# Attention layer of a streaming encoder: two low halves behind the second heads' states, two turned tiles in the states' PSUM banks

## The chip, the cores and the metric

The kernel runs on one core of one Trainium2 chip, in fp32 and fp32r. The metric is the device time of the whole program in microseconds (us), lower is better. TensorE (PE in the views) does the products, VectorE (DVE), ScalarE (ACT) and GpSimd (POOL) the rest; SyncE (SP) issues the loads of weights.

## The reference, cut to what matters

Two layers over 640 frames (512 of a prompt, and 8 streams of 16 new frames), 1024 features. The second layer's mixer is gated linear attention, and the change lies in its core:

```python
def step(s, inp):                       # one chunk of 64 frames, 4 heads, DK=128, DV=256
    qi, ki, vi, bi = inp                # bi: cumulated log decay inside the chunk
    att = where(mask, (qi * exp(bi)) @ (ki * exp(-bi)).T, 0)
    o = (qi * exp(bi)) @ s + att @ vi
    s_new = exp(b_last)[..., None] * s + (ki * exp(b_last - bi)).T @ vi
    return s_new, o
...
o = rms_norm(o, g_onorm)                # per head
y = (o * silu(r)) @ w_out               # r = h @ w_in[r columns]
```

## The kernel before, in words

Activations lie with features on the partitions and the 640 frames in the free dimension, as two halves of 320. The 512 prompt frames are four tiles t = 0 to 3 of 128 frames, which is two chunks of 64 each; the streams are tile 4. Weights come in units of 1024 x 256. A unit is loaded by SP to one of two places of `stage`, ScalarE copies it to its high half `wh` (`hi`, L1856) and VectorE takes the difference to the low half `wl` (`lo`, L1214, 128x2048). Each product is three matmuls, high by high, high by low and low by high. SP loads a unit into a place once the `lo` that last read this place is done (`load`, L517).

The attention's core is an order written out by hand, `CORE` near the top. Each engine walks through this one list and issues what the step asks of it, strictly in this order; there is no planner. The steps are:

- `("ends", h)`: PE turns the keys with decay of head h.
- `("scores", t)`: PE the attention scores (L1075), DVE masks them (L1744).
- `("kv", h, i)`: PE products of keys and values of four streams (L1091), DVE adds them to the streams' states `Ss` (L1793); with i = 1 DVE then norms the head's output.
- `("kvp", t, p)`: the same for the prompt's tile t and the heads 2p and 2p+1: PE L1124, four DVE instructions L1810 on the states `S`. The two chunks of the tile go to bank `KV_BANK` (6) and bank 7. `s_mid` counts the tile's even chunks, `s_done` the odd ones.
- `("out", h)`: PE output of the streams (L1109, L1112). `("o", t)`: PE output of tile t, first attention by values (L1133), then queries by states (L1140), which waits for `s_mid` of the second pair of heads.
- `("norm", t)`: DVE (L1755, L1759) and POOL (L2405) norm tile t.
- `("turn", t, i)`: PE transposes four blocks of normed output to bank `TURN_BANK` (3) (L1166), ACT copies them out (L2234). `TURNS` lists them in order; turn n waits for `o_back` to count n, the copies done.
- `("r", n)`: PE one quarter of a unit of the r columns, 24 matmuls (L1154), to bank 0 or 1; DVE scales it (L1823), ACT takes its SiLU (L2226). The unit n // 4 is `U_R + n // 4`; its `lo` has to be done before.
- `("gate", k)`: DVE (L1834), ACT (L2238) and DVE (L1766) make one of the eight blocks of the output projection's input.

Before a `kv` or `kvp` step PE waits until DVE has emptied the two banks of the step before it of that kind (`kv_free`). In the DVE walk, `lo(U_R + 2)` stands behind the scaling of r 5, `lo(U_R + 3)` behind that of r 9, `lo(U_OUT1)` behind r 12. After the core the output projection follows (L591, units `U_OUT1` on), whose first unit takes the banks 4 to 7 and waits block by block for the gates. A boundary of layers comes next (L2287, L674, L720), then the FFN.

The part of the list that the prediction speaks of:

```python
("scores", 1), ("r", 4), ("kvp", 0, 0), ("r", 5), ("kvp", 0, 1), ("o", 0), ("kvp", 1, 0), ("norm", 0), ...
("kv", 3, 0), ("r", 9), ("kv", 3, 1), ("turn", 1, 0), ("scores", 3), ("turn", 1, 1), ("kvp", 2, 0), ("r", 10),
("kvp", 2, 1), ("o", 2), ("kvp", 3, 0), ("norm", 2), ("r", 11), ("kvp", 3, 1), ("turn", 4, 0), ("o", 3), ...
("turn", 2, 0), ("r", 13), ("turn", 2, 1), ("turn", 3, 0), ("gate", 0), ("gate", 1), ("r", 14), ("turn", 3, 1), ...
```

Of the kernel before, what the change touches and what calls it, by code (L numbers as in the profile page):

```python
# [9 lines left out]
ACT = mybir.ActivationFunctionType  # L10
ALU = mybir.AluOpType

P = 128
# [41 lines left out]
U_R = U_VV + 4  # L55
# [71 lines left out]
def encoder(nc, a):  # L127
    with ExitStack() as ctx:
# [58 lines left out]
        ident = cst[:, 0:P]  # L187
# [36 lines left out]
        qk = at("qk", o_hh, [8, T])  # L224
# [26 lines left out]
        ps = ctx.enter_context(nc.psum_tensor("ps", [P, 8, 512], F32))  # L251
# [50 lines left out]
        att_full, att_done, kv_full, s_done = sem("att_full"), sem("att_done"), sem("kv_full"), sem("s_done")  # L302
# [4 lines left out]
        o_turned, o_back = sem("o_turned"), sem("o_back")  # L307
# [15 lines left out]
        SCORES_BANK, TURN_BANK, O_BANK, KV_BANK = 2, 3, 4, 6  # L323
# [71 lines left out]
        def tile(t):  # L395
            return slice(t * P, (t + 1) * P)

        def state(c):

            return S[(c + 1) % 3]  # L400

        def norm_banks(g):

# [174 lines left out]
        def _(pe):  # L578
# [369 lines left out]
            for u in range(1, 4):  # L948
# [16 lines left out]
                for h in range(2):  # L965
                    last = part(views(u), banks4(u), xh, xl, 1, h, range(KB), KB)
# [191 lines left out]
            def turn_o(t, i):  # L1158

                n = TURNS.index((t, i))  # L1160
                pe.wait_ge(o_normed, max(SO_NORMED) if t == 4 else O_NORMED[t])
                pe.wait_ge(o_normed, SO_NORMED[2 if CORE.index(("out", 2)) < CORE.index(("turn", t, i)) else 0])
                if n:
                    pe.wait_ge(o_back, n)
                for k in range(4):
                    last = pe.transpose(ps[:, TURN_BANK, tile(k)], qk[:, 4 * i + k, tile(t)], ident)  # L1166
                last.then_inc(o_turned, 1)

            for what, *n in CORE:
# [31 lines left out]
        def _(dve):  # L1201
# [8 lines left out]
            def lo(u):  # L1210

                dve.wait_ge(w_hi, u + 1)
                s = u % 2
                dve.tensor_tensor(wl[:, s].rearrange("p k c -> p (k c)"), stage[:, s, :],  # L1214
                                  f32(wh[:, s].rearrange("p k c -> p (k c)")), ALU.subtract).then_inc(w_lo, 1)
# [552 lines left out]
            for what, *n in CORE:  # L1768
                if what == "ends":
                    h, = n  # L1770
                    dve.wait_ge(kt_full, h + 1)
                    for i in range(2):
                        last = dve.tensor_scalar(km[i][:, tile(h)], span(KT_BANK[h])[:, tile(4)], par[:, i:i + 1], None, ALU.mult)
                    last.then_inc(km_done, 1)
                elif what == "scores":
                    t, = n
                    if t == 4:
                        dve.wait_ge(cleared, 3)
                        masked(0, 2, 2)
                        lo(U_R + 1)  # L1780
                    else:
                        if t >= 2:
                            dve.wait_ge(o_full, t - 1)
                        masked(t + 1, t % 2, 1)
                elif what == "kv":
                    h, i = n
                    if i == 0:
                        dve.wait_ge(so_full, h + 1)
                    for q in (2 * i, 2 * i + 1):
                        dve.wait_ge(skv_full, 4 * h + q + 1)  # L1790
                        for odd in range(2):
                            b = 2 * q + odd
                            dve.scalar_tensor_tensor(Ss[:, h % 2, b, :], Ss[:, h % 2, b, :], elast[:, h, STREAMS + b:STREAMS + b + 1],  # L1793
                                                     ps[:, KV_BANK + q % 2, odd * DV:(odd + 1) * DV], ALU.mult, ALU.add).then_inc(ss_done, 1)
                    if i == 1:
                        normed(4, [h])
                elif what == "kvp":
                    t, p = n
                    dve.wait_ge(kv_full, 2 * t + p + 1)
                    if t:  # L1800
                        dve.wait_ge(o_full, t)
                        dve.wait_ge(s_done, 2 * t + p - 1)
                    else:
                        dve.wait_ge(x_spilled, 16 * 2)
                    for odd in range(2):
                        c = 2 * t + odd
                        if odd:
                            dve.wait_ge(s_mid, 2 * t + p + 1)
                        for h in (2 * p, 2 * p + 1):
                            last = dve.scalar_tensor_tensor(state(c + 1)[:, h, :], state(c)[:, h, :], elast[:, h, c:c + 1],  # L1810
                                                            ps[:, KV_BANK + odd, (h % 2) * DV:(h % 2 + 1) * DV], ALU.mult, ALU.add)
                        last.then_inc(s_done if odd else s_mid, 1)
                elif what == "norm":
                    normed(n[0], list(range(HEADS)))
                elif what == "r":
                    i, = n
                    k, h = divmod(i, 2)
                    if i % 4 == 3:
                        dve.wait_ge(w_used, used(U_R + i // 4))
                    else:  # L1820
                        dve.wait_ge(r_full_piece, 3 * (i // 4) + i % 4 + 1)
                    cols = slice(h * HALF, (h + 1) * HALF)
                    dve.tensor_tensor(rg[:, k, cols], ps[:, i % 2, 0:HALF], rs[:, cols], ALU.mult).then_inc(r_scaled, 1)  # L1823
                    if i == 5:
                        lo(U_R + 2)
                    elif i == 9:
                        lo(U_R + 3)
                    elif i == 12:
                        lo(U_OUT1)
                elif what == "gate":  # L1830
                    k, = n
                    dve.wait_ge(r_silu, 2 * k + 2)
                    dve.wait_ge(o_back, TURNS.index((3, k // 4)) + 1)
                    dve.scalar_tensor_tensor(rg[:, k, :], qk[:, k, :], gain(O_NORM + k), rg[:, k, :], ALU.mult, ALU.mult).then_inc(gated, 1)  # L1834
                    if k:
                        gated_lo(k - 1)
# [9 lines left out]
        def _(act):  # L1846
# [367 lines left out]
            for what, *n in CORE:  # L2214
                if what == "ends":
                    h, = n
                    act.wait_ge(kt_full, h + 1)
                    act.activation(kend[:, 0:4, tile(h)], span(KT_BANK[h])[:, 0:PROMPT].rearrange("p (t n) -> p t n", n=P), ACT.Copy).then_inc(kt_done, 1)
                    if h == 3:
                        hi(U_R + 1)  # L2220
                elif what == "r":
                    i, = n
                    k, h = divmod(i, 2)
                    cols = slice(h * HALF, (h + 1) * HALF)
                    act.wait_ge(r_scaled, i + 1)
                    act.activation(rg[:, k, cols], rg[:, k, cols], ACT.Silu).then_inc(r_silu, 1)  # L2226
                    if i in (4, 8):
                        hi(U_R + 1 + i // 4)
                    elif i == 11:
                        hi(U_OUT1)  # L2230
                elif what == "turn":
                    t, i = n
                    act.wait_ge(o_turned, TURNS.index((t, i)) + 1)
                    act.activation(qk[:, 4 * i:4 * i + 4, tile(t)], ps[:, TURN_BANK, :].rearrange("p (k n) -> p k n", n=P), ACT.Copy).then_inc(o_back, 1)  # L2234
                elif what == "gate":
                    k, = n
                    act.wait_ge(gated, k + 1)
                    act.activation(oh[:, k, :], rg[:, k, :], ACT.Copy).then_inc(xh_done, 1)  # L2238
                elif what in ("out", "o"):
                    if what == "out":  # L2240
                        heads, t = n, 4
                        act.wait_ge(so_full, n[0] + 1)
                    else:
                        heads, t = range(HEADS), n[0]
                        act.wait_ge(o_full, n[0] + 1)
                    for h in heads:
                        src = ps[:, SO_BANK[h % 2], 0:DV] if what == "out" else span(O_BANK, D)[:, h * DV:(h + 1) * DV]
                        if norms[0]:
                            act.wait_ge(o_squared, norms[0])
                        norms[0] += 1  # L2250
                        act.activation(o_sq_junk[:], src, ACT.Square, accum_out=ss[:, 4 * t + h:4 * t + h + 1]).then_inc(o_squared, 1)
# [218 lines left out]
```

## Time and profile before

| | |
|---|---|
| median of 3 runs | 1393.26 us (1391.85 to 1393.56) |
| the profiled execution's own time | 1392.26 us |
| its span, first to last instruction | 1390.5 us |
| PE busy | 1353.0 us, 97% of the span |
| DVE, ACT, POOL busy | 819.5, 530.7, 391.8 us |
| mean granted clock of TensorE | 0.995 |

The busy shares are of the whole span. The core of the attention layer is the stretch from 765 to 882 us; the rows further down are from it and from the boundaries of layers. An idle time in brackets at the end of a timeline row is the time that this engine stood still just before, and the arrow names what ended it.

### The profile page before, as it was taken

How to read it: one execution, taken by the hardware profiler on the slowest of the kernel's cores; microseconds unless marked ns; L12 is line 12 of the kernel's file. 1: busy time of each engine (PE TensorE's matmuls, PEld its weight loads, DVE VectorE, ACT ScalarE, POOL GpSimd, SP SyncE). 2: the span in 40 equal slices, each digit the busy share in tenths (PEclk: the TensorE clock that was granted, in tenths of full speed). 3: DMA queues.
4: the chain of work that ended last, by engine and by line, in shares of the span. 5: the costliest groups of instructions: out<-in, count | busy, mean ns of one | idle time of the engine just before them, and what ended most of it. 6: DMA issues, size and time to landing. Idle time of an engine off the chain costs nothing.

```text
span 1390.5 us, 20049 instructions
## 1 busy us (share of the span) xinstructions
PE 1353.0 (97%) x8677; PEld 1274.9 (92%) x8677; DVE 819.5 (59%) x944; ACT 530.7 (38%) x743; POOL 391.8 (28%) x299
## 2 busy tenths in 40 slices
PE   7999989999999999998999999999999999999998
PEld 7988989999999999998898877998989898999997
DVE  5256586865555646567543555557685565555655
ACT  6123252442433434435334323334244243433434
POOL 3241142433323333115001111024343333423315
PEclk9999999999999999999999999999999999999999
DMA  7322114122122222141432332412322222232223
GB/s 238 105 69 69 42 77 141 61 92 91 61 91 64 91 89 91 61 160 44 153 123 90 96 112 87 161 61 87 111 61 92 91 78 86 80 92 62 91 97 131
DMA packets 88998, 131.45 MB, mean 95 GB/s; under 512 B 2559, under 2 KB 69963, under 8 KB 88142
## 3 DMA queue, kind: packets, MB, share of 16 engines
q1 hardware_dynamic: 84256, 108.64, 23.9%
q0 software_dynamic: 3808, 19.42, 4.0%
q10 hardware_dynamic: 846, 2.11, 0.4%
q8 instruction: 68, 1.11, 0.3%
q14 instruction: 20, 0.16, 0.0%
HBM read 114.42 MB, written 15.74 MB: 94 GB/s over the span
## 4 chain that ended last, share of the span: by engine, by line
PE 80%; DVE 12%; ACT 4%; issue 2%; POOL 1%; DMA 0%; POOLq 0%; DVEq 0%; SPq 0%; ACTq 0%
PE ps L600 26%; PE ps L591 16%; PE ps L682 9%; PE ps L637 6%; PE ps L1154 4%; PE ps L797 4%; PE ps L852 4%; PE ps L839 3%; PE ps L860 1%; DVE wl L1214 1%; DVE wl L1377 1%; POOL x L2287 1%; DVE up L1444 1%; PE ps L720 1%; PE ps L737 1%
## 5 line engine op out<-in xcount | busy, mean ns | idle before, releaser
L1214 DVE TENSOR_TENSOR wl<-stage,wh 128x2048 fp32r<-128x2048 f32 x54 | 131.1, 2429 | 78.6 <-ACT wh L1865 44.4
L2356 POOL TENSOR_TENSOR wsum<-stage 128x512 f32<-128x512 f32 x36 | 46.7, 1297 | 401.6 <-DVE wl L1377 250.4
L1856 ACT ACTIVATE wh<-stage 128x2048 fp32r<-128x2048 f32 x44 | 83.9, 1908 | 154.2 <-PE ps L591 80.2
L1377 DVE TENSOR_TENSOR wl<-wsum,wh 128x2048 fp32r<-128x2048 f32 x36 | 82.5, 2291 | 30.1 <-ACT wh L1885 29.8
L1953 ACT ACTIVATE gate<-ps 128x320 f32<-128x320 f32 x72 | 31.2, 434 | 143.0 <-PE ps L600 143.0
L1370 DVE TENSOR_TENSOR wbl<-stage,wbh 128x1024 fp32r<-128x1024 f32 x36 | 44.4, 1233 | 67.2 <-ACT wbh L1875 67.2
L1976 ACT ACTIVATE hh<-up 128x1280 fp32r<-128x1280 f32 x22 | 28.0, 1273 | 102.2 <-DVE up L1446 76.8
L591 PE MATMUL ps<-xh,wh 128*128 128x320 f32 x288 | 65.9, 310 | 1.1 <-DVE la L1711 0.8
L600 PE MATMUL ps<-xq,wh 128*128 128x320 f32 x288 | 64.7, 312 | 1.4 <-ACT gate L1953 1.4
L591 PE MATMUL ps<-xh,wl 128*128 128x320 f32 x288 | 65.6, 309 | 0.0
L591 PE MATMUL ps<-xl,wh 128*128 128x320 f32 x288 | 65.6, 309 | 0.0
L2359 POOL TENSOR_TENSOR wsum<-stage,wsum 128x512 f32<-128x512 f32 x36 | 65.5, 1821 | 0.0
L600 PE MATMUL ps<-xq,wbh 128*128 128x320 f32 x288 | 63.9, 309 | 0.0
L2270 POOL TENSOR_TENSOR small<-small 64x5 f32<-64x5 f32 (+1 forms) x10 | 14.2, 1419 | 172.5 <-DVE small L1232 172.5
L682 PE MATMUL ps<-xh,wh 128*128 128x320 f32 x192 | 60.3, 314 | 2.4 <-ACT rs L1918 1.6
L1870 ACT ACTIVATE wbh<-stage 128x1024 fp32r<-128x1024 f32 x36 | 37.9, 1052 | 61.8 <-PE ps L797 31.6
L2361 POOL TENSOR_TENSOR wsum<-stage,wsum 128x512 f32<-128x512 f32 x36 | 60.4, 1677 | 2.8
L682 PE MATMUL ps<-xh,wl 128*128 128x320 f32 x192 | 59.3, 309 | 0.0
L682 PE MATMUL ps<-xl,wh 128*128 128x320 f32 x192 | 59.3, 309 | 0.0
L1397 DVE TENSOR_TENSOR hl<-up,hh 128x1280 fp32r<-128x1280 f32 x22 | 43.3, 1967 | 26.8 <-ACT hh L1976 26.8
L2287 POOL TENSOR_TENSOR x<-x,y 128x320 f32<-128x320 f32 x42 | 50.0, 1214 | 25.6 <-DVE y L1322 25.6
L1506 DVE TENSOR_TENSOR yF<-yF,ps 128x512 f32<-128x512 f32 (+1 forms) x55 | 32.4, 635 | 36.3 <-PE ps L839 19.5
(376 smaller groups left out, 4425.0 us busy)
## 6 DMA issues: line engine op xcount, KB each, us to landing
stage<-w_ffn_gate SPq DMA_DIRECT2D x22, 1024.0 KB, 5.3
stage<-w_ffn_up SPq DMA_DIRECT2D x22, 1024.0 KB, 5.3
stage<-w_ffn_down SPq DMA_DIRECT2D x22, 1024.0 KB, 5.1
stage<-w_in_odd SPq DMA_DIRECT2D x12, 1024.0 KB, 5.3
x_spill<-x POOLq DMA_DIRECT2D x3, 2560.0 KB, 10.8
x<-x_spill SPq DMA_DIRECT2D x3, 2560.0 KB, 10.2
stage<-w_in_even SPq DMA_DIRECT2D x6, 1024.0 KB, 5.3
stage<-w_out_even SPq DMA_DIRECT2D x4, 1024.0 KB, 5.4
```

The source lines that it names most:

```text
L591: last = pe.matmul(out[:, m, h, :], w[:, k, m * P:(m + 1) * P], mv_[:, place(k) if place else k, h * HALF:(h + 1) * HALF], start=(k == 0 a ...
L600: last = pe.matmul(out, wt[:, k, :], mv_[:, k, :], start=(first and k == 0 and n == 0), stop=(k == 3 and n == 2), skip_group_check=True)
L637: last = pe.matmul(ps[:, bank[t], :], mv_[:, 4 * i + k, tile(t)], w[:, k, :], start=(i == 0 and k == 0 and n == 0), stop=(i == 1 and k == ...
L682: last = pe.matmul(out[:, m, h, :], w[:, k, m * P:(m + 1) * P], mv_[:, place(k) if place else k, h * HALF:(h + 1) * HALF], start=(k == 0 a ...
L797: last = pe.matmul(banks4(g + j)[:, m, h, :], w[:, k, m * P:(m + 1) * P], mv_[:, place(k), h * HALF:(h + 1) * HALF], start=(k == 0 and c = ...
L852: last = pe.matmul(ps[:, tile_bank(1, t), 0:width], mv_[:, place(k), tile(t)], w[:, k, :], start=(k == 0 and j == 0), stop=(k == nk - 1 an ...
L1214: dve.tensor_tensor(wl[:, s].rearrange("p k c -> p (k c)"), stage[:, s, :], f32(wh[:, s].rearrange("p k c -> p (k c)")), ALU.subtract).the ...
L1377: dve.tensor_tensor(wsl[:, u % 2, :], wsum[:].rearrange("p i c -> p (i c)"), f32(wsh[:, u % 2, :]), ALU.subtract).then_inc(w_lo, 1)
L1856: act.activation(wsh[:, u % 2, :], flat_stage(u), ACT.Copy).then_inc(w_hi, 1)
L2287: pool.tensor_tensor(half(x, i), half(x, i), half(y, i), ALU.add).then_inc(x_added_pool, 1)
L2359: pool.tensor_tensor(s2, a22, s3, ALU.subtract).then_inc(s_sums, 1)
L2361: pool.tensor_tensor(s4, a12, s2, ALU.subtract).then_inc(s_sums, 1)
```

## The change

Three things change. `lo(U_R + 2)` is issued by DVE behind its part of `("kvp", 0, 1)`, no longer behind r 5. `lo(U_R + 3)` is issued behind `("kvp", 2, 1)`, no longer behind r 9. The turned parts (2, 1) and (3, 0) go to the banks 6 and 7, where they wait for the last states (`s_done` 8) and no longer for the copy before them; the part (3, 1), still in bank 3, waits for the copy of (2, 0) alone.

```diff
+        def turn_bank(t, i):
+
+            return {(2, 1): KV_BANK, (3, 0): KV_BANK + 1}.get((t, i), TURN_BANK)
...
-                if n:
-                    pe.wait_ge(o_back, n)
+                if turn_bank(t, i) != TURN_BANK:
+                    pe.wait_ge(s_done, 8)
+                elif n:
+                    pe.wait_ge(o_back, n - 2 if (t, i) == (3, 1) else n)
                 for k in range(4):
-                    last = pe.transpose(ps[:, TURN_BANK, tile(k)], qk[:, 4 * i + k, tile(t)], ident)
+                    last = pe.transpose(ps[:, turn_bank(t, i), tile(k)], qk[:, 4 * i + k, tile(t)], ident)
                 last.then_inc(o_turned, 1)
...
                         last.then_inc(s_done if odd else s_mid, 1)
+                    if (t, p) in ((0, 1), (2, 1)):
+                        lo(U_R + 2 + t // 2)
...
-                    if i == 5:
-                        lo(U_R + 2)
-                    elif i == 9:
-                        lo(U_R + 3)
-                    elif i == 12:
+                    if i == 12:
                         lo(U_OUT1)
...
-                    act.activation(qk[:, 4 * i:4 * i + 4, tile(t)], ps[:, TURN_BANK, :].rearrange("p (k n) -> p k n", n=P), ACT.Copy).then_inc(o_back, 1)
+                    act.activation(qk[:, 4 * i:4 * i + 4, tile(t)], ps[:, turn_bank(t, i), :].rearrange("p (k n) -> p k n", n=P), ACT.Copy).then_inc(o_back, 1)
```

## Rows read from the trace of the kernel before

**Rows 1.** The waits, 765 to 882 us: engine and line that waited, for whom, us, times, longest.

```profile
PE ps L1124 <- DVE Ss L1793: 1.3, 1, 1.3
PE ps L1166 <- ACT qk L2234: 1.2, 1, 1.2
PE ps L1140 <- DVE S L1810: 0.6, 1, 0.6
```

**Rows 2.** The chain that ended last, 799 to 813 us: start, us, what.

```profile
801.16 2.28 DVE wl L1214
803.45 0.80 DVE S L1810 x2
```

**Rows 3.** The timeline of PE around o 0: start, us, instruction, [idle before].

```profile
801.71 1.99 PE L1133 MATMUL ps<-vv,att 128*128 128x256 f32 x8
804.28 1.95 PE L1140 MATMUL ps<-S,qk 128*64 128x256 f32 x16 [0.58 <-DVE S L1810]
806.16 1.14 PE L1124 MATMUL ps<-vv,kend 64*128 64x256 f32 x8
```

**Rows 4.** The timeline of DVE, the states of kvp (1, 0).

```profile
807.35 1.78 DVE L1810 SCALAR_TENSOR_TENSOR S<-S,elast,ps 128x256 f32<-128x256 f32 x4 [2.21 <-PE ps L1124]
```

**Rows 5.** The chain that ended last, 834 to 842 us.

```profile
835.84 2.20 DVE wl L1214
838.04 1.58 DVE Ss L1793 x4
```

**Rows 6.** The timeline of PE: kv (3, 1), turn (1, 1), kvp (2, 0).

```profile
835.78 0.60 PE L1091 MATMUL ps<-vv,km_odd 32*128 32x256 f32 x4
...
837.74 0.63 PE L1166 MATMUL ps<-cst,qk 128*128 128x128 f32 x4
839.66 1.13 PE L1124 MATMUL ps<-vv,kend 64*128 64x256 f32 x8 [1.29 <-DVE Ss L1793]
```

**Rows 7.** The timeline of DVE, the states of kvp (3, 0).

```profile
850.48 1.78 DVE L1810 SCALAR_TENSOR_TENSOR S<-S,elast,ps 128x256 f32<-128x256 f32 x4 [3.09 <-PE ps L1124]
```

**Rows 8.** The timeline of SP, 833 to 850 us.

```profile
838.07 0.37 SPq L517 DMA_DIRECT2D stage<-w_out_odd  x1
```

**Rows 9.** The DMA issues, 765 to 882 us: size, median us from issue to landing.

```profile
stage<-w_out_odd SPq DMA_DIRECT2D x3, 1024.0 KB, 5.2
```

**Rows 10.** The timeline of PE, turn (2, 1) and turn (3, 0).

```profile
867.30 0.60 PE L1166 MATMUL ps<-cst,qk 128*128 128x128 f32 x4
869.12 0.63 PE L1166 MATMUL ps<-cst,qk 128*128 128x128 f32 x4 [1.22 <-ACT qk L2234]
```

**Rows 11.** The timeline of ACT, copies of a bank: keys (bank 4), turn (3, 0).

```profile
765.81 0.59 ACT L2218 ACTIVATE kend<-ps 128x512 f32<-128x512 f32 x1
...
869.79 0.60 ACT L2234 ACTIVATE qk<-ps 128x512 f32<-128x512 f32 x1 [0.81 <-PE ps L1166]
```

**Rows 12.** The timeline of DVE: the first two gates; the low half of U_OUT1+1.

```profile
870.49 1.68 DVE L1834 SCALAR_TENSOR_TENSOR rg<-qk,gains,rg 128x640 f32<-128x640 f32 x2 [2.50 <-ACT qk L2234]
...
885.88 2.29 DVE L1214 TENSOR_TENSOR wl<-stage,wh 128x2048 fp32r<-128x2048 f32 x1 [0.98 <-ACT wh L1856]
```

**Rows 13.** The chain that ended last, behind the core.

```profile
877.21 28.16 PE ps L591 x192
```

**Rows 14.** Stretches: from:to, length, busy us (instructions) of PE, PEld, DVE, ACT, POOL, granted clock, DMA.

```profile
634.00:642.00 8.00, 6.58 (x23) 5.55 (x22) 6.48 (x13) 3.74 (x9) 5.41 (x6) 0.58 0.33 115
940.00:950.00 10.00, 8.82 (x53) 7.54 (x53) 9.00 (x18) 5.56 (x13) 7.17 (x8) 1.00 0.01 2
182.00:188.00 6.00, 4.70 (x19) 4.26 (x20) 5.10 (x10) 2.76 (x6) 4.13 (x5) 0.73 0.01 3
800.60:806.00 5.40, 4.82 (x33) 3.19 (x32) 4.35 (x6) 0.47 (x1) 0.89 (x1) 1.00 0.91 301
```

**Rows 15.** The chain that ended last, first and third boundary of layers.

```profile
184.77 5.46 POOL x L2287 x5
...
945.56 5.49 POOL x L2287 x5
```

## The prediction

> **What bounds the kernel now.** I read the span table first: TensorE is busy for 97% of the span, so a change gains only where TensorE stands still, or where it does less work. This change takes no work away. So I listed the waits of the attention core. The reader is to see that only three of them are TensorE's own (the rest of that list belongs to engines that have time), that each occurs once, and that they are L1140 for the states, L1124 for the streams' states and L1166 for a copy [rows 1]. The long waits of the list, of ACT and POOL, cost nothing. Then I read the chain of waits around each of the three, to see what stood in the way, and the timelines of the two engines there, to see when each could have begun. The granted clock is 1.00 around the first stall [rows 14], so no clock hangs on it there.
>
> All sums are made against the profiled execution's own 1392.26 us (its span is 1390.5 us). It lies 1.0 us under the median of the three runs, 1393.26 us; what is saved in it is taken off the median.
>
> **Part 1: lo(U_R + 2) behind the states of kvp (0, 1).** Before, DVE starts this 2.28 us instruction at 801.16, and only behind it the states, whose first two instructions end at 803.45 + 0.80 = 804.25 [rows 2]. PE has finished attention by values of o 0 at 801.71 + 1.99 = 803.70 and starts queries by states at 804.28, after 0.58 us of standing still [rows 3]. After, DVE is free for the states at about 801.2. The products of kvp (0, 1) are issued directly ahead of L1133, so they are there at about 801.8. The even chunk's two instructions take 0.80, so they end near 802.6, 1.1 us before PE asks. The whole wait goes: 0.58 us. Back to back, PE's groups overlap by a little more: L1140 ends at 804.28 + 1.95 = 806.23 where the next starts at 806.16 [rows 3], 0.07. So the first term is 0.65 us.
>
> What is late next? The moved `lo` now stands ahead of the states of kvp (1, 0). The four instructions of kvp (0, 1) end near 801.8 + 1.78 = 803.6 (the duration by [rows 4]), the `lo` runs to 805.9. The products of kvp (1, 0) end at 806.16 + 1.14 = 807.30, and DVE starts 0.05 later, after 2.21 us idle [rows 3, 4]; with PE 0.65 earlier that is 806.7. The `lo` fits with 0.8 us to spare. Its reader, r 8, is several steps further down, and its high half is made at r 4, ahead of either place: before, it did not wait. The load into `stage` that waits for this `lo` (the first unit of w_out) leaves SP some 2.4 us later; its high half isn't made before r 11.
>
> **Part 2: lo(U_R + 3) behind the states of kvp (2, 1).** Before, the chain is `lo` from 835.84 for 2.20, then the four instructions on the streams' states from 838.04 for 1.58, and PE's kvp (2, 0) at 839.66 [rows 5, 6]. PE ended its last turn at 837.74 + 0.63 = 838.37, so it stood 1.29 us. After: the products of kv (3, 1) are done at 835.78 + 0.60 = 836.38 [rows 6]; DVE starts 0.05 later and takes 1.58 to 1.65, end at 838.0 to 838.1. That is 0.3 us before PE is through with its turn. This is the tightest place of the sum: the whole 1.29 goes, with 0.07 of overlap 1.36 us, and were the states another 0.5 us later, 0.2 of it would stay.
>
> The moved `lo` then has the gap ahead of the states of kvp (3, 0): DVE stood 3.09 us there [rows 7], and 2.28 us fit, 0.8 spare. If it did not fit, kvp (3, 1), norm 2 and o 3 would all be queued behind it. Its reader is r 12, after that. On SP's queue the load of the second unit of w_out waits for this `lo`. It left at 838.07 [rows 8] and will leave about 9 us later, near 847.5 in the old clock reading, and lands 5.2 us after [rows 9], 853. The low half made from it starts at 885.88 [rows 12] and its high half is made just ahead of that, so some 30 us are left. Behind this load in SP's queue come the other units of w_out and the return of x. The next of them waits for a `lo` behind r 12 anyway, and is not delayed. Cost of the moved queues: nothing.
>
> **Part 3: turn (2, 1) and (3, 0) in banks 6 and 7.** Before, turn (2, 1) ends at 867.30 + 0.60 = 867.90 and turn (3, 0) starts at 869.12, after 1.22 us of standing for the copy of bank 3 [rows 10]. After, the two run directly one behind the other. The new wait, for the last states, stands ahead of turn (2, 1), turn (3, 0) and r 14 on PE's queue. Those states are those of kvp (3, 1), some ten microseconds ahead in the order, so it is met. (3, 1) needs the copy of (2, 0), which lies before r 13's end. So 1.22 goes, with the overlap 1.29 us. No row before shows a turned tile in bank 6 or 7. The nearest rows are copies of 128x512 out of bank 4 and bank 3, 0.59 and 0.60 us [rows 11]: the bank makes no difference that these rows show. I take nothing, with 0.6 us (the copy twice as long, or PE standing for one) as the upper bound of a loss. A gain beside the wait has no mechanism.
>
> The gates must follow, or the stall moves to the output projection. The copy of (3, 0) started at 869.79, after ACT had waited 0.81 [rows 11], and the first gate at 870.49 [rows 12]. Without the wait the copy follows the one before it, some 0.9 us earlier, and so do the gates, while PE gains 1.3. DVE thus loses 0.4 us against PE. PE needs the low half of U_OUT1+1 for its second unit, at 877.21 + 28.16 / 2 = 891.3 (192 matmuls are two units) [rows 13]; it is done at 885.88 + 2.29 = 888.2 [rows 12]. Of 3.1 us of slack, 2.7 are left. These 28.16 us are without a stop now, and stay so.
>
> **The sum.** 0.65 + 1.36 + 1.29 = 3.3 us. By the three idle times alone it is 3.09. Everything behind 877 us hangs on PE, or on engines that follow it, so it moves forward whole. 1392.26 - 3.3 = 1388.96 for a profiled execution, 1393.26 - 3.3 = 1390.0 us for the median. That is 0.24%. I call under 0.2% (2.8 us) no change, about what a measurement of this kernel can tell; the forecast is just outside.
>
> **A rule weighed.** At the third boundary the clock stays at 1.00, at the first it fell to 0.73 on average over six microseconds, and at the second to 0.58 over eight [rows 14], though the three do the same kind of work. In each case TensorE had been stopping and starting just before. The Trainium skill, "TensorE: Matmul & The Clock Gate", section "What's actually happening", says that the activity monitor judges freely running windows that do not start with the kernel. By that rule moving the work by 3 us can change whether the third boundary is judged idle, and this is the last rival below. The trace agrees as far as it shows one boundary without the fall and two with it.
>
> **The rivals.**
>
> *One term does not come.* The tight one is part 2: if the states of kv (3, 1) end later than reckoned, or if a small wait appears at turn (3, 0) or at the gates, 1.3 us stays. Then the gain is 2.0 and the median 1391.3. For it speaks the margin of 0.3 us; against it that the same four instructions took 1.58 in the chain.
>
> *The change doesn't do what it says*: each wait is replaced by another that was just hidden behind it, so PE's three stops shrink to no less than half, gain at most 1.5, 1391.8. Against it speak the 1.1 us that part 1 leaves.
>
> *The low halves stand in the way at their new places.* If either `lo` starts late, the states of kvp (1, 0) and kvp (3, 0) wait for it, and with them the norm and everything in DVE's queue. The two gaps leave 0.8 us each. From there each us later is a us lost. Were the whole 2.28 of both on the path, the loss would be 4.6 against the gain of 3.3: 1394.6, slower than before. Against it: both high halves are made well ahead, and both gaps are wider than the instruction [rows 4, 7].
>
> *The clock falls at the third boundary.* Where it fell at the first, it cost nothing: the chain there is POOL's adds, 5.46 us against 5.49 at the third, where it did not fall [rows 15]. At the second it was at 0.58 for 8 us, which on the path would be (1 - 0.58) x 8 = 3.4 us. So the price is 0 to 3.4, likely near 0 by the same chain, and 1393.4 at the most, which would swallow the gain. I count it as a case of its own from 1.5 us on.
>
> **How the numbers follow.** Forecast 0.74, one term missing 0.11, doesn't do what it says 0.04, low halves in the way 0.05, clock 0.06. The predicted time is 1390.0. Within its own case the range is 1389.0 to 1391.0 (a bound of 0.6 for the banks, a run's scatter of some 0.8). To leave out no more than 2 in 10, the range reaches over the next two cases: 1388.8 to 1391.9. Faster by over 0.2% (under 1390.5) is most of the forecast's case: 0.64. Within 0.2%: the rest of it, the two rivals with a part of the gain and most of the clock's case: 0.31. Slower by over 0.2% (over 1396.0) would need the low halves in the way and another cost, or a fall of the clock that lasts through the boundary: 0.05.
>
> **What would show it.** In the waits of the core of the changed kernel, L1140, L1124 and L1166 have no entry for DVE's states or ACT's copy. In DVE's timeline the two 2.28 us instructions L1214 stand behind four L1810 each, and some idle time for L1124 is left behind them, about 0.8 us. The r pieces end, and L591 starts, 3.3 us earlier, near 873.9, and L591's 28.16 us have no stop. The distance from there to the end is as before. The prediction is wrong if a wait of over 0.3 us appears at one of the three places or ahead of kvp (1, 1), turn (0, 0), o 3 or the second unit of L591, or if the core ends 3.3 us sooner and the end doesn't.

## The result, and where the time went

The changed kernel takes 1388.86 us (median of 9 runs, 1387.57 to 1389.77), the kernel before 1393.09 us (9 runs, 1391.12 to 1394.85). The ratio is 0.9969, with a 95% interval of 0.9960 to 0.9979: 4.2 us faster by the medians, 2.9 to 5.6 by the interval. Forecast were 3.3 us. Two further measurements of the same pair (below) gave 0.9974 and 0.9978.

The profiled execution of the changed kernel has a span of 1386.3 us, 4.2 us less than before's 1390.5. The lines of `kernel.py` have moved down by 4 to 8: L1140 is now L1144, L1124 is L1128, L1133 is L1137, L1154 is L1158, L1166 is L1172, L1214 is L1220, L1810 is L1816, L591 is L595.

First the waits. In the list for 765 to 882 us, the three entries of [rows 1] are gone, and no other of PE's matmuls is in it. The longest ones left are of engines that have time:

```profile
POOL small L2409 <- DVE small L1761: 72.5, 8, 14.6
ACT rg L2230 <- DVE rg L1831: 53.6, 16, 5.8
DVE rg L1831 <- PE ps L1158: 19.2, 10, 2.9
```

The chain that ended last in this stretch is now PE's from the kvp (0, 1) to the end of the core; the pieces around the three former stops and the first piece behind the core:

```profile
799.61 1.06 PE ps L1128 x8
800.67 1.92 PE ps L1137 x8
802.59 1.88 PE ps L1144 x16
...
836.10 0.51 PE ps L1172 x4
836.61 1.06 PE ps L1128 x8
...
860.82 3.52 PE ps L1158 x24
864.34 0.87 PE ps L1172 x8
865.22 3.51 PE ps L1158 x24
```

L1144 begins 1.92 us after L1137, with no stop. L1128 follows the turn. The turns (2, 1) and (3, 0) are one piece of eight transposes and 0.87 us, where [rows 10] had two with 1.22 us between them.

DVE's timeline, with the idle time before an instruction in brackets, shows the two low halves (L1220) at their new places and what is left of the two gaps:

```profile
800.72 1.78 DVE L1816 SCALAR_TENSOR_TENSOR S<-S,elast,ps 128x256 f32<-128x256 f32 x4 [0.59 <-PE ps L1128]
802.41 2.28 DVE L1220 TENSOR_TENSOR wl<-stage,wh 128x2048 fp32r<-128x2048 f32 x1
805.58 1.78 DVE L1816 SCALAR_TENSOR_TENSOR S<-S,elast,ps 128x256 f32<-128x256 f32 x4 [0.89 <-PE ps L1128]
...
842.50 1.78 DVE L1816 SCALAR_TENSOR_TENSOR S<-S,elast,ps 128x256 f32<-128x256 f32 x4 [0.58 <-PE ps L1128]
844.19 2.28 DVE L1220 TENSOR_TENSOR wl<-stage,wh 128x2048 fp32r<-128x2048 f32 x1
847.36 1.78 DVE L1816 SCALAR_TENSOR_TENSOR S<-S,elast,ps 128x256 f32<-128x256 f32 x4 [0.89 <-PE ps L1128]
```

The 2.21 us of [rows 4] and the 3.09 us of [rows 7] have become 0.89 us each.

Now the sum. Four landmarks of the timelines cut the span: DVE's first mask of keys (the start of the core), the first matmul of the output projection (its end), the copy of the norm's scales at the third boundary (L1918, now L1922), and the end. In us:

| | to the core | core | to the scales | to the end | span |
|---|---|---|---|---|---|
| before | 765.77 | 111.28 | 89.23 | 424.22 | 1390.5 |
| after | 764.65 | 107.87 | 89.36 | 424.42 | 1386.3 |
| difference | -1.12 | -3.41 | +0.13 | +0.20 | -4.2 |

So 3.41 of the 4.2 us are from the core, where the change is. 1.12 us come from ahead of the core, where both programs issue the same work. What moves the three other columns is the question of the experiments.

### The profile page after: what moved, and what is told of

Same layout as the page of the kernel before. It is cut to its first block, busy times and chain, and to the rows that moved or that the text cites. A ratio compares the mean times of both kernels' runs of the same rounds, so it can differ in the third digit from the quotient of the medians.

```text
span 1386.3 us, 20049 instructions
## 1 busy us (share of the span) xinstructions
PE 1355.0 (98%) x8677; PEld 1275.6 (92%) x8677; DVE 819.6 (59%) x944; ACT 530.4 (38%) x743; POOL 391.9 (28%) x299
## 4 chain that ended last, share of the span: by engine, by line
PE 79%; DVE 12%; ACT 4%; issue 2%; POOL 2%; DMA 0%; POOLq 0%; DVEq 0%; SPq 0%; ACTq 0%
PE ps L604 26%; PE ps L595 16%; PE ps L686 9%; PE ps L641 6%; PE ps L1158 4%; PE ps L801 4%; PE ps L856 4%; PE ps L843 3%; POOL x L2291 1%; PE ps L864 1%; DVE wl L1383 1%; DVE up L1450 1%; DVE wl L1220 1%; DVE acc L1359 1%; DVE up L1429 1%
## 5 line engine op out<-in xcount | busy, mean ns | idle before, releaser
L1220 DVE TENSOR_TENSOR wl<-stage,wh 128x2048 fp32r<-128x2048 f32 x54 | 131.5, 2434 | 78.7 <-ACT wh L1869 44.4
L595 PE MATMUL ps<-xh,wh 128*128 128x320 f32 x288 | 65.9, 310 | 1.0 <-DVE la L1717 0.8
L595 PE MATMUL ps<-xl,wh 128*128 128x320 f32 x288 | 65.6, 309 | 0.0
L595 PE MATMUL ps<-xh,wl 128*128 128x320 f32 x288 | 65.6, 309 | 0.0
L2363 POOL TENSOR_TENSOR wsum<-stage,wsum 128x512 f32<-128x512 f32 x36 | 65.6, 1822 | 0.0
```

The source lines that it names most:

```text
L595: last = pe.matmul(out[:, m, h, :], w[:, k, m * P:(m + 1) * P], mv_[:, place(k) if place else k, h * HALF:(h + 1) * HALF], start=(k == 0 a ...
L2363: pool.tensor_tensor(s2, a22, s3, ALU.subtract).then_inc(s_sums, 1)
```

## The experiments

Theory A: the change is worth the three stops of the core, 3.4 us, and nothing else; the other columns scatter by about 1 us from one execution to the next, whatever the kernel. Theory B: the change gains in a fourth place as well. Two of the prediction's rivals, that the low halves stand in the way and that the clock falls, are tried beside it.

**The pair again (e1, e10) and the kernel before against itself (e5).** No edit.

> The changed kernel once more, unaltered. Theory A (the three stalls make 3.4 us, the rest of the 4.2 us between the two medians is what differs from execution to execution ahead of the core): a gain of 3.4 us over the kernel before, 0.24%, give or take 0.8; in the profile the core, from the first r piece's end to the start of L595, is 104.55 us again, and what lies ahead of it scatters by about 1 us. Theory B (the change has a fourth effect that the core does not show, such as another clock at a boundary): a gain of 4.2 us or more again, with the same 4.2 us in the profile.

> The kernel before, unaltered, as a run of its own: how far two medians of one kernel lie apart. Theory A (the 0.8 us by which the first measurement went past the core's 3.4 us is scatter): a ratio of 1.000 with an interval of about 0.0009 to each side, a core of 111.28 us from DVE's first mask of keys to the start of the output projection as before, and other parts of the program that differ by up to 1 us with nothing changed. Theory B (the changed kernel gains elsewhere too): the parts outside the core repeat within 0.1 us.

> The changed kernel once more, beside the one with POOL's wait, on one chip. The core is 107.87 us for the third time; the gain over the kernel before is 3.4 us give or take 0.8 us by what its clock and its meetings of DVE and POOL happen to be. If it were 4.2 us or more for a second time, the effect would not be all in the core.

Measured: e1 1389.81 us (10 runs) against 1392.91 (32 runs of before), ratio 0.9974, interval 0.9965 to 0.9983. e10 1388.61 us (8 runs) against 1391.28 (18 runs), 0.9978, interval 0.9968 to 0.9989. e5, the kernel before against itself: 1392.19 us (11 runs) and 1393.20 (21 runs), 0.9998, interval 0.9989 to 1.0007. The medians of one kernel lie 1.0 us apart there, though the ratio is 0.9998. By medians the three measurements of the change are -4.2, -3.1 and -2.7 us, by ratios -4.3, -3.6 and -3.1 us. A gain of 3.4 us is a ratio of 0.9976, which lies in all three intervals.

The stages of all profiled executions, in us. The expectations of e1 to e4 count the core from the end of the first r piece, 107.96 us in before and 104.55 us in after; the table counts it from the first mask of keys, as above. The difference is 3.41 us either way.

| | to the core | core | to the scales | to the end | span |
|---|---|---|---|---|---|
| before | 765.77 | 111.28 | 89.23 | 424.22 | 1390.5 |
| e5, before again | 764.61 | 111.31 | 89.90 | 424.18 | 1390.0 |
| after | 764.65 | 107.87 | 89.36 | 424.42 | 1386.3 |
| e1, after again | 764.81 | 107.86 | 90.87 | 424.56 | 1388.1 |
| e10, after again | 763.92 | 107.86 | 89.25 | 424.27 | 1385.3 |
| e2, part 1 alone | 764.32 | 110.64 | 89.91 | 425.23 | 1390.1 |
| e3, part 2 alone | 765.66 | 109.92 | 89.92 | 424.30 | 1389.8 |
| e4, part 3 alone | 765.63 | 109.86 | 89.25 | 425.16 | 1389.9 |
| e6, first low half twice | 764.09 | 109.22 | 89.92 | 424.37 | 1387.6 |
| e7, second low half twice | 764.64 | 108.97 | 89.92 | 424.37 | 1387.9 |
| e8, idle matmuls | 765.75 | 107.85 | 89.92 | 425.48 | 1389.0 |
| e9, POOL waits | 764.75 | 107.86 | 89.24 | 424.25 | 1386.1 |

The core repeats within 0.03 us wherever its kernel is the same: 111.28 and 111.31, and 107.85 to 107.87 five times. The other columns move by 1.9, 1.6 and 1.3 us, and they don't follow the change: before again reaches its core 1.16 us sooner than before did. Behind the core the changed kernel took 513.78, 515.43 and 513.52 us in its three profiles, the kernel before 513.45 and 514.08. Theory A holds, theory B falls. The 1.12 us ahead of the core in the first pair differ from execution to execution; most of them are found below, at the second boundary.

**Each part alone (e2, e3, e4).**

```diff
# e2: part 1 alone
-                    if (t, p) in ((0, 1), (2, 1)):
-                        lo(U_R + 2 + t // 2)
+                    if (t, p) == (0, 1):
+                        lo(U_R + 2)
...
+                    if i == 9:
+                        lo(U_R + 3)
# and turn_bank always TURN_BANK, the waits for o_back as before
```

> Only part 1: lo(U_R + 2) behind the states of kvp (0, 1), all else as before. Theory A: the core is 0.65 us shorter than before's 107.96 us, so 107.3, and the time 0.65 us less; the moved instruction finds its gap and no wait for L1124's readers appears. Rival (the low half stands in the way of kvp (1, 0)): the core is as long as before or longer, and DVE's states of kvp (1, 0) start directly behind the low half.

> Only part 2: lo(U_R + 3) behind the states of kvp (2, 1), all else as before. Theory A: the core is 1.36 us shorter, 106.6 us, and the time 1.4 us less. Rival (the low half stands in the way of kvp (3, 0)): up to 2.3 us less gain, so up to 0.9 us slower than before, with L1144 of o 3 waiting for the states.

> Only part 3: the turned parts (2, 1) and (3, 0) in banks 6 and 7, both low halves where they were. Theory A: the core is 1.41 us shorter as in the changed kernel (1.29 by the prediction), 106.55 us, and the time 1.4 us less. Rival (the banks matter or the gates take it back): less than 0.7 us in the time, with a stop in L595 ahead of one of its blocks.

Measured: e2 1392.12 us, ratio 0.9994 (interval 0.9986 to 1.0003); e3 1392.00, 0.9995 (0.9986 to 1.0004); e4 1391.41, 0.9989 (0.9980 to 0.9997). The times alone tell only the third from no change. The cores tell all: 111.28 - 110.64 = 0.64 us, 111.28 - 109.92 = 1.36 us, 111.28 - 109.86 = 1.42 us. Their sum is 3.42 us, and the whole change takes 3.41 off the core: the three parts don't touch each other. The waits of PE in the core of e2 show that part 1 removed its own entry and left the other two:

```profile
PE ps L1128 <- DVE Ss L1799: 1.3, 1, 1.3
PE ps L1172 <- ACT qk L2240: 1.2, 1, 1.2
```

Part 2's full size also settles a fear of the prediction: the streams' states, reckoned to end 0.3 us ahead of PE, were in time.

**The low halves put in the way (e6, e7).** The moved low half is computed twice at its place, so that 2.28 us more stand in the gap.

```diff
# e6; in e7 the same with (2, 1) and U_R + 3
+                    if (t, p) == (0, 1):
+                        if True:
+                            dve.wait_ge(w_hi, U_R + 2 + 1)
+                            s2 = (U_R + 2) % 2
+                            step(dve.tensor_tensor(wl[:, s2]..., stage[:, s2, :], f32(wh[:, s2]...), ALU.subtract))
                     if (t, p) in ((0, 1), (2, 1)):
                         lo(U_R + 2 + t // 2)
```

> The changed kernel with lo(U_R + 2) done twice at its new place, 2.3 us more in a gap that has 0.8 us to spare by the prediction. The rival of the low halves in the way says that from there each us later is a us lost: the core, 107.87 us in the changed kernel, becomes 109.3 to 109.4, with L1144, the turn (0, 0) or L1128 waiting for DVE. If PE has slack of its own further on, less.

> The same with lo(U_R + 3) behind kvp (2, 1): 2.3 us more where 0.8 are to spare. By the rival's price 1.5 us is lost and the core is 109.3 us. By the order of the list there is a second slack behind, as PE has r 11 and kvp (3, 1) ahead of the next reader of these states: then less than 0.5 us is lost.

Measured (one profiled execution each): cores of 109.22 and 108.97 us, 1.35 and 1.10 us more than 107.87. PE's waits in the core, of e6 and then of e7:

```profile
PE ps L1172 <- DVE qk L1765: 1.4, 1, 1.4
```

```profile
PE ps L1137 <- DVE qk L1765: 0.9, 1, 0.9
```

In e6 the turn (0, 0) waits for the norm that stands behind the late states. There 2.28 less the 0.89 us that were spare is 1.39, and 1.35 were lost: from the end of the gap, each us late is a us lost. In e7 it is o 3 that waits for norm 2, and 0.3 us less is lost than 1.39: PE has a little slack of its own there, not the second large slack with which the expectation had less than 0.5 us lost. So this rival's mechanism and price are real; its condition isn't met by 0.9 us in both places.

**The clock at the boundaries (e8).** The granted clock fell at 31 of the 36 boundaries of the twelve profiles, though not for equally long. At the second boundary, 634 to 642 us, it was at 0.58 in before [rows 14] and 1.00 in after, where its fall came earlier. At the third boundary, where before had shown none, it fell in after (0.72 over 936 to 942 us) and fell far longer in e1. The stretches of after, then of e1 (columns as in [rows 14]):

```profile
634.00:642.00 8.00, 6.65 (x38) 5.67 (x39) 7.11 (x14) 4.46 (x10) 6.13 (x6) 1.00 0.30 107
936.00:942.00 6.00, 5.81 (x28) 4.97 (x27) 4.86 (x12) 2.33 (x6) 3.50 (x3) 0.72 0.01 3
```

```profile
936.00:948.00 12.00, 10.94 (x44) 9.67 (x43) 10.37 (x20) 6.22 (x15) 7.79 (x8) 0.57 0.01 1
```

The chain that ended last shows when a fall costs. In after, POOL's adds are on it behind the spread. In e1 PE's own products are, 12.27 us for 66 of them:

```profile
941.16 5.48 POOL x L2291 x5
```

```profile
940.38 1.43 PE ps L678 x2
941.81 12.27 PE ps L724 x66
954.09 4.69 PE ps L741 x32
```

The stage up to the scales is 90.87 us there. Elsewhere it is 89.23 to 89.36 or 89.90 to 89.92 us; the step of 0.67 between these two groups is a meeting of DVE and POOL (next experiment), and e1 had this meeting too. So the long fall cost 1.0 us. The short falls of the third boundary cost 0.0 to 0.1: without a fall the stage took 89.23 (before) and 89.92 us (e8), with one 89.24 to 89.36 and 89.90 to 89.92.

The second boundary explains most of the 1.12 us in the first pair. In before the fall there lay on PE's products behind the spread, in after it was over by then. The piece of the chain behind the spread, of before and then of after:

```profile
637.02 12.18 PE ps L720 x66
```

```profile
636.82 5.49 POOL x L2291 x5
```

From the spread (634.39 and 634.16 us) to the copy of the scales (665.77 and 664.65) before took 31.38 us and after 30.49. e4, at 0.58 over 634 to 642 us like before, took 31.46, and e5, with most of its fall over by then, 30.65. The difference of the first pair is 0.9 of the 1.12 us by which after reached its core sooner, at a place where both programs issue the same work. The Trainium skill, "TensorE: Matmul & The Clock Gate", section "What's actually happening", says the clock comes down after an idle spell and that when it is judged is not tied to the program. The traces agree: one program, e1 and after and e10, had the fall of the third boundary last 10, 3.4 and 3.4 us; another, before and e5, had none and 3.4 us.

e8 keeps PE busy ahead of its waits:

```diff
+                def warm(count):
+                    for _ in range(count):
+                        pe.matmul(ps[:, 4 * (g % 2), HALF:], wh[:, u % 2, 0, 0:P], half(xh, 0)[:, 0:512 - HALF], start=False, ...)
...
                     if i == 1:
+                        warm(8)
                         pe.wait_ge(acc_empty, g)
                         sum_half(B, 1)
+                        warm(2)
                     elif i == 4:
+                        warm(3)
                         spread_half(B, 1)
# and warm(3) ahead of the last pass of blocks 3 and 4
```

> The changed kernel with idle matmuls (128x192, results unread) ahead of PE's waits at the three boundaries of layers: 8 ahead of the first sum, 2 behind it, 3 ahead of the last pass of blocks 3 and 4, 3 ahead of the spread. If the falls of the clock there (3.4 to 10 us at half clock in the profiles so far) come from PE's own stops and cost up to 0.9 us at the second and 1.6 us at the third boundary, the clock stays at 1.00 at most boundaries and the time is 0.5 to 1.5 us under the changed kernel's, 1388 us. If the falls are not PE's to prevent, the clock falls as before, and the extra matmuls cost 0 to 1 us.

Measured: 1389.89 us, ratio 0.9977 (0.9968 to 0.9986), no better than the changed kernel's 0.9969 to 0.9978. In its one profile the clock did not fall at the first and third boundary, and fell for 3.4 us at the second. That the idle matmuls did this is likely but not shown: e9 and e10, without them, had no fall at the first boundary either, and before none at the third. The stretches of e8:

```profile
182.00:188.00 6.00, 5.17 (x32) 4.43 (x31) 5.11 (x10) 2.74 (x6) 4.14 (x4) 1.00 0.01 3
634.00:642.00 8.00, 6.58 (x31) 5.82 (x30) 7.10 (x14) 4.44 (x10) 5.34 (x6) 0.79 0.42 132
936.00:942.00 6.00, 5.10 (x38) 4.54 (x37) 4.96 (x8) 2.96 (x7) 2.91 (x3) 1.00 0.01 3
```

The time did not follow. This profile's span is 2.7 us longer than after's, and 2.3 of it are three instructions of DVE that met POOL, described next: the spread of the third boundary, and the multiplication by gate of either layer (2.60 and 2.59 us, in after 1.85 and 1.70):

```profile
243.42 2.60 DVE L1425 TENSOR_TENSOR up<-up,gate 128x1280 f32<-128x1280 f32 x1
```

What the idle matmuls themselves cost or spared can't be told beside that. The short falls had cost 0.0 to 0.1 us at the third boundary, with POOL's adds on the chain meanwhile, and only a fall that lies on PE's products, 0.9 to 1.0 us in before and e1, would have been worth preventing. A miss, for the price expected of the fall.

**DVE and POOL meeting (e9).** What makes "to the end" 424.2 in most and 425.2 or more in e2, e4 and e8? One instruction: DVE multiplies up by gate (L1409, later L1415) near 1003 us, while POOL sums weights. The timelines of DVE and POOL, from before and then from e2:

```profile
1004.14 1.65 DVE L1409 TENSOR_TENSOR up<-up,gate 128x1280 f32<-128x1280 f32 x1
...
1004.52 2.42 POOL L2361 TENSOR_TENSOR wsum<-stage,wsum 128x512 f32<-128x512 f32 x1
```

```profile
1002.72 2.63 DVE L1415 TENSOR_TENSOR up<-up,gate 128x1280 f32<-128x1280 f32 x1
...
1002.71 1.29 POOL L2367 TENSOR_TENSOR wsum<-stage,wsum 128x512 f32<-128x512 f32 x1
```

Where DVE is first, it takes 1.65 (1.49 in e3, e5 and e10) and POOL's sum is stretched from 1.29 to 2.42. Where POOL is first by 0.01 us, its sum takes 1.29 and DVE is stretched to 2.63. Each ends nearly its own full length behind the other: in before POOL at 1006.94, 1.15 us after DVE, in e2 DVE at 1005.35, 1.35 us after POOL. So one waits until the other has ended, and who waits makes 1.0 us on the path. The starts in the records don't always tell who is first. In e10 POOL's is 0.01 us ahead as in e2, and yet DVE was not held up. From its timelines of DVE and POOL:

```profile
998.88 1.49 DVE L1415 TENSOR_TENSOR up<-up,gate 128x1280 f32<-128x1280 f32 x1
...
998.87 2.66 POOL L2365 TENSOR_TENSOR wsum<-stage,wsum 128x512 f32<-128x512 f32 x1
```

The Trainium skill, "GPSIMD Engine Reference", section "Specifications", says that GpSimd's SBUF interfaces are shared with VectorE and contend with its instructions that have two inputs in SBUF. The trace agrees: both inputs of this multiplication are in SBUF. At the third boundary the same shows in the instruction that spreads the norm (`diag`, two inputs in SBUF, POOL adding beside it). From the chains of before and of e5, the same kernel:

```profile
943.65 0.41 DVE diag L1237
```

```profile
942.52 1.08 DVE diag L1237
```

These 0.67 us are the 89.23 against 89.90 us of the two. All seven profiles whose stage is 89.90 us or more, e1's and e8's among them, have the long form of this instruction, the five others the short one. e9 lets POOL wait:

```diff
                 pool.wait_ge(s_sums, 4 * n + 3)
+                if (p, j) == (PLAIN, 0):
+                    pool.wait_ge(hid_done, PLAIN * (layer + 1))
                 pool.tensor_tensor(s4, a12, s2, ALU.subtract).then_inc(s_sums, 1)
```

> The changed kernel, but POOL's last weight sum of the first Strassen pair of a layer waits until DVE has multiplied up by gate (L1415, two inputs in SBUF). In the ten profiles so far these two meet near 1003 us: where DVE started first it took 1.49 to 1.70 us and POOL 2.42 to 2.63, where POOL started first or within 0.05 us DVE took 2.59 to 2.64 and POOL 1.29. If they block each other for a whole instruction (theory of the shared port), L1415 is now 1.49 us and POOL's sum 1.29 us in every execution, the part from the third boundary to the end is 424.1 to 424.4 us and never 425.2, and the median is 0.2 to 1.0 us under the changed kernel's. If the lengths come from something else, L1415 still shows 1.65 or 2.6 us.

Measured: 1387.86 us (11 runs, 1387.21 to 1388.72), ratio to before 0.9976 (0.9967 to 0.9985); the changed kernel beside it on the same chip 1388.61 us and 0.9978. The medians are 0.75 us apart, the ratios say nothing sure. The two instructions in e9:

```profile
999.71 1.68 DVE L1415 TENSOR_TENSOR up<-up,gate 128x1280 f32<-128x1280 f32 x1
...
998.75 1.29 POOL L2363 TENSOR_TENSOR wsum<-stage,wsum 128x512 f32<-128x512 f32 x1
1001.54 1.30 POOL L2367 TENSOR_TENSOR wsum<-stage,wsum 128x512 f32<-128x512 f32 x1 [1.49 <-DVE up L1415]
```

POOL's last sum is 1.30 us, as expected, and can't stretch DVE any more. DVE is at 1.68 where 1.49 was expected: the sum before it, L2363, ends at 998.75 + 1.29 = 1000.04, 0.33 us after DVE's start, and DVE is 0.19 us longer. This smaller meeting is left. The expectation's "or within 0.05 us" was wrong as well: in e3 and e5 POOL started 0.02 us or less behind DVE, and DVE took 1.49. "To the end" was 424.25 us; one profile can't show that 425.2 no longer occurs.

## Why the prediction was right or wrong, point by point

**The three terms.** Part 1: 0.65 us predicted, 0.64 alone. Part 2: 1.36 predicted, 1.36 alone. Part 3: 1.29 predicted, 1.42 alone. The last is mis-sized by 0.13. The term was the idle time of 1.22 plus 0.07 of overlap, read at L1140. PE's timeline of after shows the two turns and the start of r 14:

```profile
864.18 1.03 PE L1172 MATMUL ps<-cst,qk 128*128 128x128 f32 x8
864.97 0.39 PE L1158 MATMUL ps<-xh,wh 128*128 128x320 f32 x1
```

So a turn takes 0.40 us until the next one starts, where one turn alone is 0.60 long [rows 10]: two turns overlap by 0.20. With 1.22 that is the 1.42. The core's sum is 3.41 against 3.3.

**What is late next.** The gaps were to have 0.8 us to spare and have 0.89. The load on SP's queue left at 846.50 and cost nothing. The first gate started at 866.45, 4.04 us earlier than in [rows 12], of which 3.12 had been gained by r 13: the 0.9 us that was predicted. The low half of U_OUT1+1 is done at 881.46 + 2.29 = 883.75, and PE is there at 872.68 + 14.08 = 886.76: 3.0 us of slack where 2.7 were predicted. L595 ran its 28.16 us without a stop.

**The step that failed** is the one from the core to the whole time: the sum took the three terms off 1392.26 and 1393.26 us and put every other stage at nothing. "Everything behind 877 us ... moves forward whole" held to 0.33 us; what was put at nothing without a word, the way to the core, came out 1.12 us shorter, so that the profiled execution took 1388.12 us where 1388.96 was forecast. By the runs, 0.9 of these 1.12 us are the clock's fall at the second boundary, which lay on PE's products in before and not in after. The prediction had the row of this fall (0.58 over eight microseconds) and priced only the third boundary with it. The other part is the width: the low end of 1388.8 lies 1.2 us under the forecast, with 0.8 us allowed for a run's scatter, while stages of one program differ by 1 us and more and two medians of one kernel by 1.0 us. So 3.4 us of effect came out as 4.2, 3.1 and 2.7. The first, 1388.86 us, is below the 1389.0 of the forecast's own case and at the very edge of the whole range (its ratio of 0.9969 on 1393.09 is 1388.8). The gain was missed by 0.9 us: 0.1 is the core's, by the mis-sized part 3, and the rest came from stages that the sum had left out. That the two other measurements lie nearer to 3.3 says as little for the prediction as the first says against its mechanism.

**The rivals.** One term missing: none was. The change doesn't do what it says: it does. The low halves in the way: the mechanism is real at the stated price (e6), the condition is 0.9 us away. The clock at the third boundary: it did fall in the changed kernel's profile, and in ten of the twelve (not in before, and not in e8). That before's profile showed no fall there was taken for its habit and was the exception. The chance of 0.06 was for a fall that costs 1.5 us or more, and none of these did: 0.0 to 0.1 us for the short ones, 1.0 in e1. Of the price of 0 to 3.4 the low end is borne out; 3.4 was not seen, and the fall at the second boundary, from whose row it was worked out, cost 0.9.

## What to carry to other kernels

List the waits of the engine that bounds the kernel, not the busiest group: three stops that occur once each were 3.4 us, and each came out within 0.13 us of what the timelines of two engines said. A long instruction on the engine beside it is best put where that engine waits for the bound one anyway, and the spare time of that gap, which the timeline shows, is a true limit: 1.39 us past it cost 1.35 and 1.10 us. When a change of a few us is to be measured, compare the stage in which it lies, profile against profile; that stage repeated within 0.03 us while the whole program moved by up to 2.8.

## What the runs showed of the hardware that had not been expected

A DVE instruction with two inputs in SBUF and a POOL instruction beside it take turns as wholes: 1.49 to 1.70 and 2.42 to 2.66 us, or 2.58 to 2.63 and 1.29 us, and a few hundredths of a us decide which. The granted clock's falls at the boundaries differ in length between executions of one program (none, 3.4 or 10 us at the third), and they cost 0.0 to 0.1 us at the third while POOL's adds were on the path, and 0.9 to 1.0 us where PE's products behind the spread were (before's second, e1's third). Such meetings and falls make up most of what looks like noise behind the core: 0.67 us at the norm's spread, 1.0 us at the multiplication, 1.0 us for the long fall. Ahead of the core 0.9 us of the first pair's 1.12 are a fall; the differences of the other profiles there were not all traced.
